# The weight stream of a transformer layer, moved in 512 KB transfers with 4 KB rows instead of 1 MB transfers with 8 KB rows

## The chip, the cores and the metric

The kernel runs on one Trainium2 chip, the same program on all 8 NeuronCores at once. Each core computes 32 of the 256 tokens and reads its own copy of all weights from HBM. The metric is the device time of the slowest core, in microseconds (us). The kernel before takes 787.61 us, the median of 3 runs (787.51 to 788.34).

A core has a tensor engine (PE for the matmuls, PEld for its weight loads), a vector engine (DVE), a scalar engine (ACT), GpSimd (POOL) and a sync engine (SP), which here does nothing but issue transfers. Transfers run on 16 DMA engines of the core. A transfer is cut into packets, one for each contiguous row.

## The reference

One layer of a transformer, in float32, for 256 tokens of width 2048. Three kinds of attention are computed from one input projection, mixed through gates, projected and normalised; behind that stands a layer that picks 128 experts for each token out of 16384 and mixes their rows:

```python
h = x @ w_in[l]
a_q, a_k, a_v, b_q, b_kv, b_g, m_q, merge = jnp.split(h, split_at, axis=-1)
o_a = diff_attention(...)      # 8 heads, two softmaxes each
o_b = nsa_attention(...)       # 16 heads, compressed, selected and window branch
o_m = memory_attention(...)    # 4 heads over 256 memory tokens
branches = jnp.stack([o_a, o_b, o_m], axis=2)
up = jnp.einsum('btnc,ncd->btnd', branches, w_branch[l])
y = jnp.sum(gates * up, axis=2) @ w_out[l]
x = layer_norm(ALPHA * x + y, ln1_g[l], ln1_b[l])
x = layer_norm(ALPHA * x + peer_ffn(x, ...), ln2_g[l], ln2_b[l])
```

In `peer_ffn` each token's experts are rows of two tables, `peer_u` and `peer_v`, of 2048 floats (8 KB) each: first the dot product of the token with each u row, then a weighted sum of the v rows.

## The kernel before

**The stream.** All dense weights are packed on the host into one array `stream` of 176 slots (`SLOTS`). A slot is 128 partitions by 2048 floats (`HW`), thus 8 KB for a partition and 1 MB in all. In SBUF there is a ring of 8 such slots (`RING`, the tile `raw_ring`). The table `STREAM` (lines 66 to 88) fixes the order of the slots, and the tensor engine uses them up in just that order. When a slot's last matmul is done it raises the semaphore `s_used` by one. SP walks through the slots in a loop (line 349): from the ninth on it waits until the slot 8 places back is used, and then issues the transfer of the next one into its place (line 353). So there are never more than 8 slots on their way or waiting to be used.

**Who waits for a landed slot.** Each place of the ring has a semaphore `s_ring`, which a finished transfer raises by 16 (one for each DMA engine). The tensor engine waits for it in `landed` (line 609) before the matmuls of a "light" slot: these multiply the core's own 32 tokens (the groups of L619, L676, L721, L827 and L968). 28 of the slots are "heavy": keys and values of all 256 tokens. For these ACT waits in `high` (line 404), rounds the slot to a high part in two halves (L398, output `high_weights`), POOL subtracts to get the low part (L370, output `low_ring`), and the tensor engine does three times as many matmuls (L657 and L660). PE, ACT and POOL hold nothing that is timed otherwise than by these semaphores.

**The phases.** Up to some 410 us heavy and light slots alternate. Then come light slots alone (the projections, then the queries of the expert layer, L968), until 580 us. From 576 us on GpSimd fetches the rows of the experts by indirect transfers (line 384): 32 for the u table, each used by one vector instruction (L1241), and 32 for the v table, each used by matmuls of L984. Each of them is 128 rows of 8 KB. They go through a queue of their own (q0); SP's transfers are q1, ACT's q10. ACT issues few: three at the start, 24 small copies that lay out a bias table (line 420), and four of late constants (line 560).

**Where the data come from.** `kernel` builds `stream` on the host (line 1296) by stacking the slots, each `[128, 2048]`, so a slot is 1 MB of contiguous HBM and a partition's row 8 KB of it.

Of the kernel before, what the change touches and what calls it, by code (L numbers as in the profile page):

```python
# [32 lines left out]
P = 128  # L33
# [26 lines left out]
RING = 8  # L60
SCRATCH = 4096
HW = 2048
# [16 lines left out]
STREAM = []  # L79
# [9 lines left out]
SLOT = {x: n for n, x in enumerate(STREAM)}  # L89
SLOTS = len(STREAM)  # L90
HEAVY = [x for x in STREAM if x[0] in ("k_diff", "k_nsa", "v")]
# [33 lines left out]
def build(nc, x_t, packed, x_own, mem_t, stream, gate_lam, onehot_tab, keys_t, ln_params, band_id, u_tab, v_tab, out):  # L125
    ctx = ExitStack()
    with ctx:
        def sem(name):
            return ctx.enter_context(nc.semaphore(name))
# [3 lines left out]
        def place(name, dt, first, end):  # L133
            return first, end, nc.alloc_sbuf_tensor_at(name, [P, end - first], dt, offset=floor + 4 * first)


        parts = [place("raw_ring", F32, O_RING, O_XT), place("work", F32, O_XT, O_M1), place("main", F32, O_M1, SB)]
# [3 lines left out]
        def cut(pieces, off, n, height):  # L141
            first, _, tensor = next(x for x in pieces if x[0] <= off and off + n <= x[1])
            return tensor[0:height, off - first:off - first + n]
# [3 lines left out]
        def at(off, n, height=P):  # L147
            return cut(parts, off, n, height)
# [4 lines left out]
        ring = [at(O_RING + s * HW, HW) for s in range(RING)]  # L153
# [126 lines left out]
        s_ring = [sem(f"weights_landed_{s}") for s in range(RING)]  # L280
# [58 lines left out]
        def used_by(name, i):  # L339

            return SLOT[name, i] + 1

        @block.sync
        def _(sp):
            for q in range(2):
                part = slice(q * 2048, (q + 1) * 2048)
                sp.dma_start(xt[:, part], x_t[:, part]).then_inc(s_xt[q], 16)
            sp.dma_start(packed_sb, packed).then_inc(s_pack, 16)
            for n in range(SLOTS):
                if n >= RING:  # L350

                    sp.wait_ge(s_used, n - RING + 1)
                sp.dma_start(ring[n % RING], stream[n]).then_inc(s_ring[n % RING], 16)  # L353
            sp.wait_ge(s_norm, 2)
            sp.dma_start(out, final).then_inc(s_out, 16)
            sp.wait_ge(s_out, 16)
# [31 lines left out]
        def _(act):  # L388
# [8 lines left out]
            def copy(dst, src, **kw):  # L397
                return act.activation(dst, src, ACT.Copy, **kw)  # L398
# [5 lines left out]
            def high(n):  # L404

                slot = SLOT[HEAVY[n]] % RING
                act.wait_ge(s_ring[slot], 16 * (SLOT[HEAVY[n]] // RING + 1))
                for h in range(2):
                    part = slice(h * (HW // 2), (h + 1) * (HW // 2))

                    if n and h == 0:
                        act.wait_ge(s_half, n)
                    elif n:
                        act.wait_ge(s_used, used_by(*HEAVY[n - 1]))
                    copy(w_hi[:, part], ring[slot][:, part]).then_inc(s_hi, 1)
# [13 lines left out]
            for q in range(4):  # L429
                part = slice(q * 1024, (q + 1) * 1024)  # L430
                act.wait_ge(s_xt[q // 2], 16)
                copy(x_hi[:, part], xt[:, part]).then_inc(s_xhi, 1)
            high(0)
            for n in range(3):
                high(n + 1)
                key_copy(n)
# [6 lines left out]
            act.wait_ge(s_gl, 1)  # L443
            act.activation(gates.rearrange("p b g -> p (b g)"), ps[:, 6, 0:12], ACT.Sigmoid).then_inc(s_gates, 1)
            high(4)
            key_copy(3)
            act.wait_ge(s_rowc, 1)
# [160 lines left out]
        def _(pe):  # L608
            def landed(name, i):

                n = SLOT[name, i]
                pe.wait_ge(s_ring[n % RING], 16 * (n // RING + 1))
                return ring[n % RING]

            def bands(name, i, bank, rows_t, first, final):

                w = landed(name, i)
                for j in range(BANDS):
                    last = pe.matmul(ps[ROWS * j:ROWS * (j + 1), bank, :], rows_t, w[:, BAND * j:BAND * (j + 1)],  # L619
                                     start=first, stop=final)  # L620
                last.then_inc(s_used, 1)
# [4 lines left out]
            def keys_of_all(name, i, bank):  # L626
                w = landed(name, i).rearrange("p (c n) -> p c n", c=DC)
                for c in range(DC):
                    last = pe.matmul(ps[:, bank, 0:T], w[:, c, :], xt[:, c, :], start=c == 0, stop=c == DC - 1)
                last.then_inc(s_used, 1)  # L630
# [37 lines left out]
            for n in range(12):  # L668
                for name, i in LIGHT_1[n]:
                    if name != "q_mem":  # L670
                        own(name, i, 1 if name == "q" else 0)
                    else:
                        w = landed("q_mem", i).rearrange("p (c n) -> p c n", c=2)
                        for c in range(2):
                            for j in range(BANDS):
                                last = pe.matmul(ps[ROWS * j:ROWS * (j + 1), 4, 0:M_DH], xq[:, 2 * i + c, :],  # L676
                                                 w[:, c, M_DH * j:M_DH * (j + 1)], start=i + c == 0, stop=i == 7 and c == 1)
                        last.then_inc(s_used, 1)
# [35 lines left out]
            for i in range(8):  # L714
                heavy(*HEAVY_2[i])
                for name, k in LIGHT_2[i]:
                    if name == "wk_mem":
                        n, dd = k // 2, k % 2
# [158 lines left out]
            for i in range(5, 8):  # L877
# [5 lines left out]
                if i == 6:  # L883
                    pe.wait_ge(s_dptc, 1)
                    for q in range(2):
                        for j in range(BANDS):
                            h = 4 * q + j
# [469 lines left out]
```

## Time and profile before

| | |
|---|---|
| median of 3 runs | 787.61 us |
| the profiled execution | 788.2 us |
| its span on the slowest core (core 6) | 786.3 us (all cores 781.2 to 786.3) |
| busy: PE, DVE, ACT, POOL | 484.0, 154.4, 113.7, 223.9 us |
| moved by the core's DMA engines | 259.96 MB, mean 331 GB/s |
| of these through SP's queue | 187.57 MB |

The span runs from the first to the last instruction; the 1.9 us between it and the execution's time lie around it. A share of the DMA engines is the time in which their packets were on their way, over 16 times the stretch; because packet times are sampled where they begin, it can stand a little over 1.00 in a short stretch. "Released by" tells which event ended an engine's wait.

### The profile page before, as it was taken

The page shows a single profiled execution, that of the slowest core. Times are in us where ns is not written, and L with a number is a line of the kernel's source. Part 1 is how long each engine was busy: PE and PEld are TensorE (multiplying, and loading weights), DVE is VectorE, ACT ScalarE, POOL GpSimd, SP SyncE. Part 2 cuts the span into 40 slices and gives each one's busy share as a digit, 9 for nine tenths or more (in the row PEclk, how much of TensorE's full clock was granted, in tenths as well). Part 3 has the DMA queues.
Part 4 walks back from the last instruction along what each step waited for, and adds up shares of the span by engine and source line. Part 5 has one row for each costly group of instructions (what it writes and reads, how often), then busy time and mean ns, then how long its engine had stood idle before and what let it go on. Part 6 is the DMA issues. An engine that isn't in the chain of part 4 may idle for free.

```text
span 786.3 us, 7501 instructions; the slowest of 8 cores (781.2 to 786.3 us)
## 1 busy us (share of the span) xinstructions
PE 484.0 (62%) x3279; PEld 251.7 (32%) x3279; DVE 154.4 (20%) x273; ACT 113.7 (14%) x186; POOL 223.9 (28%) x127
## 2 busy tenths in 40 slices
PE   0397778778877959968498577566640000156655
PEld 0176655657654635535264011002210000000000
DVE  1100101000101081100121000001249978500001
ACT  1113211122221241110433000001010000000000
POOL 0124242436242233222240000000066857332200
PEclk9999899999999989989699556656655555555555
DMA  8999999999999999999989999999989999999995
GB/s 262 344 336 332 346 340 332 349 341 341 338 340 338 324 345 338 340 338 341 339 296 335 342 345 335 336 343 342 328 279 330 340 339 345 335 335 343 339 335 198
DMA packets 36957, 259.96 MB, mean 331 GB/s; under 512 B 4371, under 2 KB 5176, under 8 KB 5688
## 3 DMA queue, kind: packets, MB, share of 16 engines
q1 hardware_dynamic: 25920, 187.57, 70.4%
q0 software_dynamic: 9216, 67.11, 25.1%
q10 hardware_dynamic: 1788, 4.80, 1.9%
q8 instruction: 26, 0.43, 0.2%
q14 instruction: 7, 0.06, 0.0%
HBM read 258.41 MB, written 0.26 MB: 329 GB/s over the span
## 4 chain that ended last, share of the span: by engine, by line
DMA 66%; PE 19%; POOL 7%; ACT 2%; DVE 2%; SPq 2%; issue 1%; POOLq 0%; ACTq 0%
DMA raw_ring<-in_stream 48%; DMA raw_ring<-in_v_tab,work 14%; PE ps L660 7%; PE ps L657 6%; DMA raw_ring<-in_u_tab,work 4%; POOL low_ring L370 4%; PE ps L619 3%; ACT high_weights L398 2%; POOL raw_ring L384 2%; SPq L353 1%; PE ps L827 1%; PE ps L739 1%; POOL main L384 1%; PE ps L984 1%; DVE main L1241 1%
## 5 line engine op out<-in xcount | busy, mean ns | idle before, releaser
L370 POOL TENSOR_TENSOR low_ring<-raw_ring,high_weights 128x1024 fp32r<-128x1024 f32 x56 | 131.4, 2366 | 278.9 <-ACT high_weights L398 278.9
L619 PE MATMUL ps<-raw_ring,main 128*32 128x512 f32 x832 | 128.7, 724 | 39.2 <-DMA raw_ring<-in_stream 38.0
L660 PE MATMUL ps<-split_x,high_weights 128*128 128x256 f32 x512 | 104.8, 306 | 39.5 <-POOL low_ring L370 39.5
L984 PE MATMUL ps<-raw_ring,main 128*32 128x512 f32 x176 | 42.4, 1058 | 123.1 <-DVE main L1245 99.6
L660 PEld LDWEIGHTS ps<-split_x,high_weights 128*128 128x128 f32 x512 | 88.9, 213 | 53.0 <-issue 50.8
L398 ACT ACTIVATE high_weights<-raw_ring 128x1024 fp32r<-128x1024 f32 x56 | 56.4, 1050 | 267.5 <-DMA raw_ring<-in_stream 259.1
L660 PE MATMUL ps<-split_x,low_ring 128*128 128x256 f32 x256 | 77.4, 302 | 0.0
L657 PE MATMUL ps<-high_weights,split_x 128*128 128x512 f32 x192 | 59.4, 435 | 25.7 <-POOL low_ring L370 25.7
L384 POOL DMA_INDIRECT main<-in_u_tab,work x9 | 16.6, 1850 | 170.8 <-DVE work L1225 162.8
L619 PEld LDWEIGHTS ps<-raw_ring,main 128*32 128x32 f32 x832 | 21.4, 117 | 114.8 <-DMA raw_ring<-in_stream 79.8
L984 PEld LDWEIGHTS ps<-raw_ring,main 128*32 128x32 f32 x176 | 4.4, 140 | 159.9 <-DVE main L1245 100.0
L660 PEld LDWEIGHTS ps<-split_x,low_ring 128*128 128x128 f32 x256 | 54.3, 212 | 0.0
L657 PEld LDWEIGHTS ps<-high_weights,split_x 128*128 128x128 f32 x192 | 39.6, 211 | 40.1 <-POOL low_ring L370 16.0
L398 ACT ACTIVATE main<-ps 128x256 f32<-128x256 f32 (+4 forms) x64 | 24.9, 418 | 122.0 <-PE ps L634 35.5
L384 POOL DMA_INDIRECT raw_ring<-in_v_tab,work x22 | 30.4, 1382 | 40.8 <-PE ps L984 29.6
L1241 DVE CUSTOM_DVE_ANT_0 main<-raw_ring,main 128x2048 f32<-128x2048 f32 x17 | 39.0, 2292 | 7.8 <-DMA raw_ring<-in_u_tab,work 6.5
L968 PE MATMUL ps<-raw_ring,main 128*32 128x256 f32 x256 | 26.1, 562 | 13.1 <-DMA raw_ring<-in_stream 13.1
L657 PE MATMUL ps<-low_ring,split_x 128*128 128x512 f32 x96 | 32.1, 418 | 0.0
L1167 DVE SCALAR_TENSOR_TENSOR main<-main,ps 128x512 f32<-128x512 f32 x2 | 1.4, 686 | 146.6 <-PE ps L984 97.2
L384 POOL DMA_INDIRECT raw_ring<-in_u_tab,work x17 | 25.6, 1505 | 6.6 <-issue 4.6
L676 PE MATMUL ps<-raw_ring,main 128*32 128x256 f32 x128 | 9.7, 445 | 26.2 <-DMA raw_ring<-in_stream 26.2
L582 ACT ACTIVATE main<-main 128x512 f32<-128x512 f32 x2 | 1.4, 722 | 147.7 <-DVE main L1170 147.7
(176 smaller groups left out, 359.9 us busy)
## 6 DMA issues: line engine op xcount, KB each, us to landing
raw_ring<-in_stream SPq DMA_DIRECT2D x176, 1024.0 KB, 19.8
work<-in_x_t SPq DMA_DIRECT2D x2, 1024.0 KB, 13.5
main<-in_mem_t ACTq DMA_DIRECT2D x1, 2048.0 KB, 19.2
main<-in_keys_t ACTq DMA_DIRECT2D x1, 1024.0 KB
main<-main ACTq DMA_DIRECT2D x24, 32.0 KB, 7.1
main<-in_packed SPq DMA_DIRECT2D x1, 631.0 KB, 20.3
main<-in_gate_lam ACTq DMA_DIRECT2D x1, 512.0 KB, 9.2
raw_ring<-in_v_tab,work POOLq DMA_INDIRECT x22, 38.2
```

The costliest lines, as they stand in the source:

```text
L353: sp.dma_start(ring[n % RING], stream[n]).then_inc(s_ring[n % RING], 16)
L370: pool.tensor_tensor(ring_lo[slot][:, part], ring[slot][:, part], w_hi[:, part].bitcast(F32), ALU.subtract).then_inc(s_split, 1)
L384: pool.indirect_dma_start(nest[m % NEST], None, table, bass.IndirectOffsetOnAxis(ap=pick_u[:, m % PICKS:m % PICKS + 1], axis=0)).then_inc( ...
L398: return act.activation(dst, src, ACT.Copy, **kw)
L619: last = pe.matmul(ps[ROWS * j:ROWS * (j + 1), bank, :], rows_t, w[:, BAND * j:BAND * (j + 1)], start=first, stop=final)
L657: last = pe.matmul(ps[:, 2 + t, :], x[:, 4 * (i % 4) + c, t * P:(t + 1) * P], w[:, c, :], start=first and i % 4 + c == 0, stop=final and i ...
L660: last = pe.matmul(ps[:, 2 + at_n % 2, 0:T], w[:, c, :], x[:, c, :], start=first and c == 0, stop=final and c == DC - 1)
L676: last = pe.matmul(ps[ROWS * j:ROWS * (j + 1), 4, 0:M_DH], xq[:, 2 * i + c, :], w[:, c, M_DH * j:M_DH * (j + 1)], start=i + c == 0, stop=i ...
L739: last = pe.matmul(ps[:, 4, 0:T], r_t[:, c, :], memt[:, c, :], start=c == 0, stop=c == DC - 1)
L968: last = pe.matmul(ps[ROWS * j:ROWS * (j + 1), 1 + h, 0:T], rows_of[:, c % 4, c // 4, :], w[:, k, T * j:T * (j + 1)], start=c == 0, stop=c ...
L984: last = pe.matmul(ps[ROWS * j:ROWS * (j + 1), 0, :], spread[:, m, :], nest[g % NEST][:, BAND * j:BAND * (j + 1)], start=m == 0, stop=m == ...
L1241: dve.tensor_tensor_reduce(dot_out, nest[m % NEST], x_rep, 1.0, 0.0, ALU.mult, ALU.add, hidden[:, m:m + 1]).then_inc(s_dot, 1)
```

## The change

SP issues two transfers for each slot where it issued one. Each carries half the columns of the slot for all 128 partitions: 1024 floats, a row of 4 KB, 512 KB in all. On the host the stream is laid out as `[slot, half, 128, 1024]`, so that each half is 512 KB of contiguous HBM. Both halves raise the same semaphore by 16, and whoever waited for 16 for each round of the ring now waits for 32. The waits of SP, the order of the slots, the ring, and every instruction of the other engines stay as they are.

```diff
             for n in range(SLOTS):
                 if n >= RING:
 
                     sp.wait_ge(s_used, n - RING + 1)
-                sp.dma_start(ring[n % RING], stream[n]).then_inc(s_ring[n % RING], 16)
+                for h in range(2):
+                    sp.dma_start(ring[n % RING][:, h * (HW // 2):(h + 1) * (HW // 2)],
+                                 stream[n, h]).then_inc(s_ring[n % RING], 16)
...
             def high(n):
                 slot = SLOT[HEAVY[n]] % RING
-                act.wait_ge(s_ring[slot], 16 * (SLOT[HEAVY[n]] // RING + 1))
+                act.wait_ge(s_ring[slot], 32 * (SLOT[HEAVY[n]] // RING + 1))
...
             def landed(name, i):
                 n = SLOT[name, i]
-                pe.wait_ge(s_ring[n % RING], 16 * (n // RING + 1))
+                pe.wait_ge(s_ring[n % RING], 32 * (n // RING + 1))
...
-    stream = np.stack([parts[name][i] for name, i in STREAM])
+    stream = np.stack([parts[name][i].reshape(P, 2, HW // 2).transpose(1, 0, 2) for name, i in STREAM])
```

On SP, the only engine whose instructions change, the whole program reads so before (-) and after (+); a line is a run of equal transfers, with the tile written, the source, the shape and the count:

```order
 L347 DMA work<-in_x_t 128x2048 x2
 L348 DMA main<-in_packed 128x1262
-L353 DMA raw_ring<-in_stream 128x2048 x176
-L355 DMA out<-main 128x512
+L354 DMA raw_ring<-in_stream 128x1024 x352
+L357 DMA out<-main 128x512
 L127 UNCONDITIONAL_BRANCH
```

Nothing moved past anything else: 176 transfers of 128x2048 became 352 of 128x1024 in the same place.

## Rows read from the trace of the kernel before

**Rows 1.** The page, 40 equal slices of 19.66 us: busy tenths, then GB/s.
```profile
DMA  8999999999999999999989999999989999999995
GB/s 262 344 336 332 346 340 332 349 341 341 338 340 338 324 345 338 340 338 341 339 296 335 342 345 335 336 343 342 328 279 330 340 339 345 335 335 343 339 335 198
```

**Rows 2.** The page, the chain that ended last, by engine and by line.
```profile
DMA 66%; PE 19%; POOL 7%; ACT 2%; DVE 2%; SPq 2%; issue 1%; POOLq 0%; ACTq 0%
DMA raw_ring<-in_stream 48%; DMA raw_ring<-in_v_tab,work 14%; PE ps L660 7%; PE ps L657 6%; DMA raw_ring<-in_u_tab,work 4%; POOL low_ring L370 4%; PE ps L619 3%; ACT high_weights L398 2%; POOL raw_ring L384 2%; SPq L353 1%; PE ps L827 1%; PE ps L739 1%; POOL main L384 1%; PE ps L984 1%; DVE main L1241 1%
```

**Rows 3.** Stretches: start and end, length, busy us per engine, clock, DMA share, GB/s.
```profile
20.00:556.00 536.00, 402.79 (x2851) 237.95 (x2855) 57.19 (x127) 101.64 (x168) 131.39 (x56) 0.85 1.00 338
600.00:640.00 40.00, 0.00 (x0) 0.00 (x0) 36.52 (x33) 0.00 (x0) 33.40 (x17) 0.50 0.99 343
```

**Rows 4.** The chain in order of time: start us, length us, what.
```profile
55.92 16.33 DMA raw_ring<-in_stream
72.27 1.06 ACT high_weights L398
73.34 0.07 issue
73.41 2.38 POOL low_ring L370
75.79 0.14 issue
75.92 6.00 PE ps L660 x48
81.94 15.20 DMA raw_ring<-in_stream
```

**Rows 5.** The page, DMA queues: packets, MB, share of 16 engines' span.
```profile
q1 hardware_dynamic: 25920, 187.57, 70.4%
...
q10 hardware_dynamic: 1788, 4.80, 1.9%
```

**Rows 6.** Stretches of cores 2 and 3, the same columns as rows 3.
```profile
core 2: us, PE busy (x) PEld busy (x) DVE busy (x) ACT busy (x) POOL busy (x), PEclk, DMA share, GB/s
...
572.00:576.00 4.00, 2.61 (x24) 0.99 (x28) 0.78 (x3) 0.00 (x0) 2.26 (x3) 0.50 0.21 88
...
core 3: us, PE busy (x) PEld busy (x) DVE busy (x) ACT busy (x) POOL busy (x), PEclk, DMA share, GB/s
...
572.00:576.00 4.00, 2.37 (x21) 0.80 (x25) 0.00 (x0) 0.00 (x0) 2.96 (x4) 0.50 0.94 367
576.00:580.00 4.00, 1.50 (x16) 0.39 (x8) 0.00 (x0) 0.00 (x0) 3.15 (x4) 0.50 1.02 401
```

**Rows 7.** Stretches of cores 6 and 7, the same columns as rows 3.
```profile
core 6: us, PE busy (x) PEld busy (x) DVE busy (x) ACT busy (x) POOL busy (x), PEclk, DMA share, GB/s
...
572.00:576.00 4.00, 2.44 (x24) 0.59 (x16) 1.83 (x5) 0.00 (x0) 1.44 (x2) 0.50 0.50 211
576.00:580.00 4.00, 3.39 (x32) 1.20 (x32) 0.00 (x0) 0.00 (x0) 3.08 (x4) 0.50 0.69 223
...
core 7: us, PE busy (x) PEld busy (x) DVE busy (x) ACT busy (x) POOL busy (x), PEclk, DMA share, GB/s
...
576.00:580.00 4.00, 2.17 (x35) 1.22 (x34) 0.00 (x0) 0.77 (x2) 3.19 (x4) 0.91 1.00 408
```

**Rows 8.** The instructions of line 353: ns min/median/max, first and last start us.
```profile
L353 SPq DMA_DIRECT2D raw_ring<-in_stream x176: 327/328/6599, 2.1 to 557.1; - x176
...
DMA to landing us min/median/max: 8.7/19.8/36.7
```

**Rows 9.** The chain at the start: the stream's seventh issue on SP.
```profile
6.64 6.60 SPq L353
```

**Rows 10.** The instructions of line 420, the same columns as rows 8.
```profile
L420 ACTq DMA_DIRECT2D main<-main x24: 509/612/712, 110.0 to 176.3; - x24
```

## The prediction

> **What bounds the kernel now.** I read the slices first. The DMA engines are busy nine tenths or more in 36 of 40, and the rate lies between 324 and 349 GB/s in all but four of them, whatever the compute engines do [rows 1]. Then the chain: 66% of the span is spent in transfers, 48% in those of the weight stream, 19% on the tensor engine [rows 2]. Then the stretch in which the stream alone feeds the core, 20 to 556 us: DMA share 1.00, 338 GB/s, while PE is busy for 403 of 536 us [rows 3]. In order of time a step of the chain looks like this: a slot is released at 55.92, its next content lands 16.33 us later, ACT, POOL and PE take 1.06, 2.38 and 6.00 us, the slot is released at 81.94 [rows 4]. Those 16 us are no latency of one transfer: at 338 GB/s a slot of 1.05 MB needs 3.1 us, so some five slots stand ahead of it in the queue. The queue is never empty in this stretch, and the end is set by bytes over rate: 536 us x 338 GB/s = 181 MB. A change that leaves the bytes alone and keeps the queue filled can change the time only through the rate.
>
> **What the rate depends on.** The packets first. 176 slots make 176 x 128 = 22,528 packets of 8 KB and 16 more per transfer for the semaphore, 2,816; the few others of this queue bring it to the 25,920 counted [rows 5]. So a row is one packet today (nothing cuts it smaller already) and the change does make them smaller. Next, who holds the rate at 340. The engines can do more: core 7 moved 408 GB/s at share 1.00 from 576 to 580 us, while core 6 had a share of 0.69 [rows 7]; core 3 moved 367 and then 401 just as core 2 stood nearly still (share 0.21, 88 GB/s) [rows 6]. A core gets 400 or more when a neighbour pauses, and 338 to 343 when all stream. It isn't the pattern of addresses either: the u rows, fetched from scattered places, run at 343, the contiguous stream at 338 [rows 3]. I read this as a supply shared between cores, some 17% below what a core's engines can take (340 against 408).
>
> **The change part by part.**
>
> 1. Packets. 22,528 data packets become 45,056, and the 2,816 semaphore packets double: 25,344 more. Their fixed price from the queues: q1 spent 70.4% of 16 x 786.3 = 12,581 us, 8,857 us, for 187.57 MB, thus 47.2 us a MB. q10 carried 4.80 MB, which at that price is 227 us, but took 1.9%, 239 us; the 12 us left over 1,788 packets are 7 ns each [rows 5]. (The share is rounded to 0.1%, which leaves 3 to 10 ns; some of q10's copies are between places in SBUF, which makes this rough.) 25,344 x 7 ns over 16 engines = 11.1 us, with ends of 4.8 and 15.8. That is the price if nothing hides it. What hides it is the engines' waiting for the supply: an engine that could do 408 is granted 340, so of a mean packet (8,857 us / 25,920 = 342 ns) some 57 ns is waiting, and 7 or 14 ns more of its own work fits in. The cover isn't perfect, since a gap on one engine is only filled if another has a read to put there. I take a quarter of the price as exposed: 2.8 us. The quarter is a choice, nearest to the rows 6 and 7, by which a neighbour's gap is taken up almost whole; the ends are 0 and 15.8.
>
> 2. Issues on SP. The median issue takes 328 ns [rows 8]; 176 more are 58 us of SP's time over 555 us, in which SP otherwise only waits. But SP can't put any number of transfers on the queue: with two of x, one of constants and six of the stream ahead, the seventh of the stream held SP for 6.60 us [rows 9]. Later, with at most eight transfers on their way, the issues show no such stall (median 328, minimum 327 ns [rows 8]). I expect room for about nine transfers, so of 16 halves only nine at a time will be in the queue, and SP will spend its time inside the issue and not in the wait for `s_used`. Nine halves are 4.7 MB, or 14 us of work at 338 GB/s. Cost: nothing, as long as the queue isn't empty; a released slot lands as early as before, since the order is the same and the bytes ahead of it too. If one issue took as long as it takes to run dry, the price would be the gap, but the smallest time from issue to landing is 8.7 us today [rows 8], and a refill of 0.33 us fits in it. In the other direction there is nothing to gain.
>
> 3. Waits. The 32 instead of 16 in `high` and `landed` cost no instruction. A slot is complete when the second half is; as the two stand one behind the other on the same 16 engines, that is when it was complete before, but for one more semaphore packet (7 ns). Nobody starts on the first half, so no work comes earlier.
>
> 4. Other traffic. Expert rows go over q0 with 8 KB packets as before; from 580 us nothing is left of the stream. That part, 200 us, stays as it is.
>
> Sum: 788.2 us of the profiled execution + 2.8 + 0 + 0 = 791.0. The median shown lies 0.6 us lower, so 790.4; I say 790.
>
> Against the change speaks the Trainium skill, "DMA: Bandwidth & Descriptors", section "Rules for kernel authors": at least 1 MiB per DMA for maximum bandwidth, where its section "Anatomy of one DMA" gives about 2.0 us of fixed time to each transfer. Taken one by one, 176 more transfers would be 352 us by that page; here transfers overlap (share 1.00 over 536 us [rows 3]) and the trace gives no sign that a transfer's fixed time is paid in the queue.
>
> **The rivals.**
>
> A. The rate rises. Smaller packets mix more evenly between the engines and cores that share the supply, fewer engines starve behind another's long read, and the mean goes up. For it: the rate isn't fixed, slices with the same traffic reach 346 to 349, others 324 to 332 [rows 1]. Against it: scattered rows and contiguous ones of the same size differ by 1.5% only [rows 3], which hints that order matters little. If the stream ran at 346 where it runs at 338, the 536 us would be 524, less 12.4; at 349 less 16.9. I take 776 (788 - 12), down to 771. The same page of the Trainium skill, section "iDMA fabric", has a load stream in 4 KiB rows on both cores of a pair at about 702 GB/s in total, 351 a core; by that figure the stretch would be an estimated 516 us and the kernel 768. No run here has shown 4 KB rows, and this is why I give the case a real chance.
>
> B. The rate falls by the whole price of the packets: the gaps aren't filled. This is the other side taken to its end: 788.2 + 11.1 = 799, up to 804. For it: an engine whose packets aren't held up pays its gap in full, and nothing in the rows says how many are held up. Against it: the neighbours' gaps that were filled [rows 6, 7]. It decides from the point where more than half of the fixed price shows, 794.
>
> C. The full queue holds up ACT. If a stalled issue on SP also blocks ACT's issues, the 24 small copies of 612 ns each [rows 10] could take 1.5 us each (a half's 3.1 / 2), four after each of six heavy slots: 24 x 0.9 = 22 us more on ACT, 3.6 us for each heavy slot in a period of 12 to 13 us. Step by step of the chain ACT, POOL and PE take 9.5 us of it [rows 4], so about 0.5 us could stick each time at most, 3 us in all: 793. Only this with a step 1 at 2.8.
>
> **How the numbers follow.** What this kernel's measurement can tell from no change is about 0.2%, 1.6 us: 786.0 to 789.2. The forecast (supply bound, a small part of the gaps shows, 787 to 793) gets 0.52, A 0.30, B 0.14, C 0.04. The forecast's own range straddles the line: 0.24 of it within 0.2% and 0.28 slower. Of A I count 0.29 as faster, the rest within. That makes faster 0.29, within 0.25, slower 0.46. For the range I leave out the upper half of B and the far end of A: 773 to 800. The forecast's own range is 787 to 793.
>
> **What would show it.** Right: q1 has 51,264 packets and nearly the same MB; the rate in 20 to 556 us is 336 to 338 with share 1.00; the median from issue to landing falls from 19.8 to 12 to 15 us and the issues on SP grow beyond 1 us; the last L968 ends within 3 us of today. A would show as 343 or more over the whole stretch, B as 333 or less, both with share 1.00. Step 2 is wrong if the share in that stretch falls below 0.99, or if SP's issues stay at 328 ns. C would show in L420's issues above 1 us. The whole is wrong if the rate moves in the expert part too, where nothing was changed.

## The result, and the profile after

The changed kernel takes 799.23 us, the median of 4 runs (799.04 to 799.39), beside 787.98 us for the kernel before in the same series. The ratio is 1.0145, with a 95% interval of 1.0122 to 1.0167: 11 us slower, between 10 and 13. The forecast was 790, with a range of 773 to 800. Single executions of a kernel can fall into a slower state; the ratios leave those out, and for the run of 970 us below, where only one of six executions was free of it, no ratio is given.

The page of the changed kernel (rates and DMA share in 40 slices of 19.9 us, then packets, MB and share of each queue), which answers to [rows 1] and [rows 5]:

```profile
span 797.4 us, 7677 instructions; the slowest of 8 cores (792.2 to 797.4 us)
...
DMA  9999999999999999999999999999999999999994
GB/s 271 340 335 320 337 329 336 337 336 336 331 332 329 332 329 338 306 336 333 326 314 343 324 336 341 316 343 322 337 307 339 343 338 344 321 342 345 337 336 145
...
q1 hardware_dynamic: 51264, 187.58, 71.1%
q0 software_dynamic: 9216, 67.11, 24.9%
q10 hardware_dynamic: 1788, 4.80, 2.0%
```

The bytes are the same, the packets of the stream's queue have doubled to 51,264. The engines are as busy as can be, more than before (39 slices at nine tenths against 36), and yet the rate is lower. By stretches (start and end, length, busy us by engine, clock, DMA share, GB/s; answering [rows 3]):

```profile
20.00:556.00 536.00, 423.42 (x2803) 250.28 (x2807) 57.84 (x127) 101.62 (x168) 131.56 (x56) 0.79 1.00 331
600.00:640.00 40.00, 0.00 (x0) 0.00 (x0) 37.36 (x63) 2.60 (x3) 24.37 (x12) 0.50 1.00 341
```

The stream runs at 331 GB/s at share 1.00 where it ran at 338; the expert rows, whose packets are unchanged, run at 341 where they ran at 343. So the loss is in the stream, and not in a queue that ran empty. Before, the queue spent 70.4% of 12,581 us, 8,857 us; now 71.1% of 16 x 797.4 = 12,758 us, 9,071 us. The 214 us more over 25,344 more packets are 8.4 ns for each, and 13.4 us for each of 16 engines.

SP's issues (ns min/median/max), which answer to [rows 8], and the ACT copies, which answer to [rows 10]:

```profile
L354 SPq DMA_DIRECT2D raw_ring<-in_stream x352: 327/667/6412, 2.1 to 571.1; - x176
...
DMA to landing us min/median/max: 4.8/15.8/26.2
...
L422 ACTq DMA_DIRECT2D main<-main x24: 509/612/711, 111.2 to 178.0; - x24
```

SP is now held in its issues, but only to a median of 667 ns, and ACT's issues don't notice it. The last stream slot is multiplied at 596.0 us on the slowest core (start of the last L970; before, the last L968 began at 579.8), 16 us later, though the whole is only 11 us later. Where the rest went shows further down.

### The profile page after: what moved, and what is told of

It reads as the page before. It is cut to its first block, busy times and chain, and to the rows that moved or that the text cites. A ratio compares the mean times of both kernels' runs of the same rounds, so it can differ in the third digit from the quotient of the medians.

```text
span 797.4 us, 7677 instructions; the slowest of 8 cores (792.2 to 797.4 us)
## 1 busy us (share of the span) xinstructions
PE 510.2 (64%) x3279; PEld 265.9 (33%) x3279; DVE 155.1 (19%) x273; ACT 113.8 (14%) x186; POOL 229.2 (29%) x127
## 3 DMA queue, kind: packets, MB, share of 16 engines
q1 hardware_dynamic: 51264, 187.58, 71.1%
## 4 chain that ended last, share of the span: by engine, by line
DMA 50%; PE 28%; POOL 10%; SPq 5%; ACT 3%; DVE 2%; issue 2%; POOLq 0%; DVEq 0%; ACTq 0%
DMA raw_ring<-in_stream 36%; DMA raw_ring<-in_v_tab,work 14%; PE ps L659 8%; PE ps L662 7%; PE ps L621 5%; SPq L354 5%; POOL raw_ring L386 4%; POOL low_ring L372 3%; ACT high_weights L400 2%; POOL main L386 2%; PE ps L636 1%; PE ps L741 1%; PE ps L775 1%; POOL work L386 1%; PE ps L829 1%
## 5 line engine op out<-in xcount | busy, mean ns | idle before, releaser
L621 PE MATMUL ps<-raw_ring,main 128*32 128x512 f32 x832 | 135.7, 763 | 34.6 <-DMA raw_ring<-in_stream 33.3
L662 PE MATMUL ps<-split_x,high_weights 128*128 128x256 f32 x512 | 107.2, 311 | 38.7 <-POOL low_ring L372 38.7
L986 PE MATMUL ps<-raw_ring,main 128*32 128x512 f32 x176 | 42.6, 1061 | 117.7 <-DVE main L1247 94.2
L662 PEld LDWEIGHTS ps<-split_x,high_weights 128*128 128x128 f32 x512 | 90.9, 218 | 52.3 <-issue 48.9
L659 PE MATMUL ps<-high_weights,split_x 128*128 128x512 f32 x192 | 63.8, 462 | 18.0 <-POOL low_ring L372 18.0
L659 PEld LDWEIGHTS ps<-high_weights,split_x 128*128 128x128 f32 x192 | 43.3, 231 | 33.9 <-issue 16.7
L970 PE MATMUL ps<-raw_ring,main 128*32 128x256 f32 x256 | 26.7, 571 | 18.7 <-DMA raw_ring<-in_stream 18.7
L659 PE MATMUL ps<-low_ring,split_x 128*128 128x512 f32 x96 | 35.4, 455 | 0.0
L659 PEld LDWEIGHTS ps<-low_ring,split_x 128*128 128x128 f32 x96 | 22.0, 229 | 4.8
## 6 DMA issues: line engine op xcount, KB each, us to landing
raw_ring<-in_stream SPq DMA_DIRECT2D x352, 512.0 KB, 15.8
```

The lines of the kernel that those rows point to most:

```text
L659: last = pe.matmul(ps[:, 2 + t, :], x[:, 4 * (i % 4) + c, t * P:(t + 1) * P], w[:, c, :], start=first and i % 4 + c == 0, stop=final and i ...
L662: last = pe.matmul(ps[:, 2 + at_n % 2, 0:T], w[:, c, :], x[:, c, :], start=first and c == 0, stop=final and c == DC - 1)
L970: last = pe.matmul(ps[ROWS * j:ROWS * (j + 1), 1 + h, 0:T], rows_of[:, c % 4, c // 4, :], w[:, k, T * j:T * (j + 1)], start=c == 0, stop=c ...
L986: last = pe.matmul(ps[ROWS * j:ROWS * (j + 1), 0, :], spread[:, m, :], nest[g % NEST][:, BAND * j:BAND * (j + 1)], start=m == 0, stop=m == ...
```

## The experiments

Each run stands beside runs of the kernel before on the same chip; chips differ (the kernel before took 782 to 797 us in these series), so the ratios are what can be compared.

**Is it the rows or the number of transfers?** First run: one transfer per slot as before, but in 4 KB rows.

```diff
-                sp.dma_start(ring[n % RING], stream[n]).then_inc(s_ring[n % RING], 16)
+                sp.dma_start(ring[n % RING].rearrange("p (h m) -> p h m", h=2),
+                             stream[n].rearrange("h p m -> p h m")).then_inc(s_ring[n % RING], 16)
```

> One transfer of 1 MB for each slot, as before the change, but cut into 4 KB rows (two for each partition, from the changed kernel's layout in HBM). Theory 'packet': the 11 us lost are the fixed time of the 22,528 packets added, some 8 ns each over 16 engines, paid in full; then this kernel is as slow as the changed one but for the semaphore packets, 797 to 799 us (before 788, changed 799). Theory 'transfer': the loss comes from twice the transfers and the queue that holds SP up; then it is back at 788 to 789.

Measured: 794.19 against 782.39 us, ratio 1.0147 (1.0130 to 1.0164), the same as the changed kernel's 1.0145. The number of transfers isn't needed for the loss.

Second run: two transfers per slot with 8 KB rows, the lower and the upper 64 partitions.

```diff
+                for h in range(2):
+                    sp.dma_start(ring[n % RING][64 * h:64 * (h + 1), :],
+                                 stream[n][64 * h:64 * (h + 1), :]).then_inc(s_ring[n % RING], 16)
```

> Two transfers of 512 KB for each slot, as in the changed kernel, but each takes 64 of the 128 partitions, so the rows stay at 8 KB. Theory 'packet': only 2,816 semaphore packets are added, 1.2 us or so, thus 788.5 to 790 us. Theory 'transfer': 799, as the changed kernel.

Measured: 970.33 us (949.43 to 988.14) against 782.39, which neither theory had. The run doesn't decide the question, because it changed something else:

```profile
20.00:556.00 536.00, 345.35 (x2226) 236.06 (x2226) 43.95 (x93) 81.79 (x127) 122.77 (x53) 0.77 1.02 238
```

The engines are busy throughout and move 238 GB/s. q1's share is 79.1% of a span of 985.2 us for 28,736 packets: 16 x 985.2 x 0.791 / 28,736 = 434 ns each, where it was 342 ns. So the same question was asked again, with the even partitions in the first transfer and the odd ones in the second (`ring[n % RING][h::2, :]` from `stream[n, h]`, each 512 KB of contiguous HBM):

> Two transfers of 512 KB for each slot with rows of 8 KB, as in the run with halves of the partitions, but the first takes the even partitions and the second the odd ones, each from 512 KB of contiguous HBM, so that each transfer writes all over SBUF. Theory 'packet': only the 2,816 semaphore packets are added, 8 ns each over 16 engines, 1.4 us, so 0.2% over the kernel before of the same call. Theory 'transfer': 1.4% over it. Theory 'where it writes' for the run at 970 us: its packets took 495 ns because 64 neighbouring partitions share too few ways into SBUF; then here they are back at 385 ns.

Measured: 784.78 against 784.60 us, ratio 1.0002 (0.9989 to 1.0015).

```profile
q1 hardware_dynamic: 28736, 187.58, 70.3%
...
L354 SPq DMA_DIRECT2D raw_ring<-in_stream x352: 471/582/2702, 2.1 to 555.3; - x176
```

As many transfers as in the changed kernel, the same length of queue, SP held in its issues in the same way, and no loss. With the first run this settles it: the rows cost the time, the transfers don't. It also shows that the 970 us came from which partitions a transfer writes to, since each transfer of both runs reads 512 KB of contiguous HBM. The Trainium skill says of this, "SBUF — State Buffer", section "Door 1: The DMA port swizzle", that partitions 0 to 63 reach only half of the 16 ports into SBUF; that agrees with 238 GB/s against 338 in kind, though not as a factor of two.

**Is it a fixed price per packet, and does it hide?** Rows of 2 KB and 1 KB, one transfer per slot (the first run's edit with `h=4` and `h=8`):

> One transfer of 1 MB for each slot in 2 KB rows, four for each partition. Theory 'packet' with a fixed price: 67,584 packets more than before at 8 ns over 16 engines are 34 us, thus 820 to 824 us. Theory 'part of the price hides in the wait for HBM': the smaller the rows, the lower the demand and the more is seen or hidden in another proportion than three to one; clearly under 815 would say so. Theory 'transfer': 788.

Measured: 818.30 against 782.39 us, ratio 1.0450 (1.0433 to 1.0467).

> One transfer of 1 MB for each slot in 1 KB rows, eight for each partition. Theory 'packet paid in full, whatever the wait for HBM': 157,696 more packets at 8 ns over 16 engines are 79 us, ratio 1.10. Theory 'hidden once the engines' own demand comes near what HBM grants': eight packets of 46 ns are 368 ns, which is 356 GB/s, hardly over the 340 granted, so the time held up at HBM should shrink; ratio 1.06 or less.

Measured: 872.24 against 784.60 us, ratio 1.1109 (1.1091 to 1.1127).

The queue rows of the two, 2 KB and then 1 KB:

```profile
q1 hardware_dynamic: 93504, 187.57, 71.8%
```

```profile
q1 hardware_dynamic: 183616, 187.57, 71.5%
```

| rows | packets more than before | time more | ns a packet, over 16 engines |
|---|---|---|---|
| 4 KB, two transfers | 25,344 | 0.0145 x 788.0 = 11.4 us | 7.2 |
| 4 KB, one transfer | 22,528 | 0.0147 x 782.4 = 11.5 us | 8.2 |
| 2 KB | 67,584 | 0.0450 x 782.4 = 35.2 us | 8.3 |
| 1 KB | 157,696 | 0.1109 x 784.6 = 87.0 us | 8.8 |

It is nearly a straight line: every packet costs 7 to 9 ns, and nearly all of it shows in the kernel's time. If the gaps had gone into the engines' waiting for the supply, the price would have started low. It doesn't, even where it should hide best. The queue's own time agrees: with 1 KB rows 71.5% of 16 x 882.1 us is 10,091 us, 1,234 more than before, 7.8 ns a packet; with 2 KB rows 71.8% of 16 x 817.3 is 9,389, 532 more, 7.9 ns. The 8.8 of the last row holds something else too. The page of that run (an execution of 884 us, 12 above the median) shows the engines partly idle in slices 32 and 33, where the stream ends, for which the last experiments below have a cause:

```profile
DMA  9999999999999999999999999999999639999996
```

The kept traces also hold the time of every single packet, and these show why nothing hides. Stream packets that began between 20 and 556 us, all cores:

| rows | median ns | mean ns | mean less median, for each 8 KB |
|---|---|---|---|
| 8 KB (before) | 309 | 383.8 | 75 |
| 4 KB (changed kernel) | 159 | 196.4 | 75 |
| 2 KB | 84 | 102.2 | 73 |
| 1 KB | 46 | 55.17 | 73 |

The median shows the packet's own time: cutting 8 KB in two makes it 2 x 159 - 309 = 9 ns longer. What packets wait beyond that stays at 73 to 75 ns for each 8 KB, however small the rows. And before the change 65% of the packets took at most 314 ns: these waited for nothing, so they had no wait in which a gap could vanish.

**Is the layout in HBM a cost?** The changed kernel's transfers, read from the old layout (`stream[n][:, part]`, row pitch 8 KB):

> Two transfers of 512 KB with 4 KB rows as in the changed kernel, but read out of the old layout in HBM, where a partition's two halves lie side by side (row pitch 8 KB). Theory 'packet': the layout is no matter, 799 us. Theory 'HBM order' (the new layout reads HBM in a worse order): back towards 788. If the strided reading is itself worse, above 801.

Measured: 806.13 against 782.39 us, ratio 1.0292 (1.0265 to 1.0319). So the new layout isn't what costs the 11 us; reading 4 KB pieces out of 8 KB rows costs as much again. The page of this run shows where a part of it lies (the slices of the whole span):

```profile
DMA  8999999999999999999999999999979999999995
GB/s 261 293 312 327 320 322 326 329 336 335 299 330 330 335 333 326 328 323 334 341 317 304 331 334 339 334 337 329 332 278 320 336 345 351 324 341 347 344 338 214
```

The second and third slices move 293 and 312 GB/s, where the changed kernel has 340 and 335; that is 4 us. Slices 5 to 8 are lower too (320 to 329 against 329 to 337), and in the thirtieth the engines stand idle for a while. Why the old layout is slower, at the start above all, was not followed up.

**Do larger rows gain what smaller ones lose?** Two slots in one transfer of 2 MB, in 16 KB rows:

```diff
-            for n in range(SLOTS):
-                    sp.wait_ge(s_used, n - RING + 1)
-                sp.dma_start(ring[n % RING], stream[n]).then_inc(s_ring[n % RING], 16)
+            for n in range(0, SLOTS, 2):
+                    sp.wait_ge(s_used, n - RING + 2)
+                sp.dma_start(at(O_RING + n % RING * HW, 2 * HW), stream[n // 2]).then_inc(s_ring[n % RING // 2], 16)
```

> Two slots in one transfer of 2 MB with rows of 16 KB; SP waits until both slots of a pair are used, and a slot has landed when its pair has. Theory 'packet': 11,264 data packets and 1,408 semaphore packets less, at 8 ns over 16 engines 6.3 us less, so 0.8% under the kernel before of the same call (ratio 0.992). Against it: the ring has only four places, and where PE lags (before, 360 to 440 us) the queue can run empty; then the gain is gone, ratio 1.00 or above, with a DMA share under 0.97 in the stream.

Measured: 793.21 against 784.60 us, ratio 1.0112 (1.0086 to 1.0138), slower. Its slowest core, in two stretches:

```profile
440.00:540.00 100.00, 56.34 (x258) 11.90 (x258) 5.89 (x11) 4.44 (x9) 0.00 (x0) 0.65 1.00 344
280.00:400.00 120.00, 89.47 (x547) 53.37 (x549) 21.39 (x56) 25.47 (x47) 28.04 (x12) 0.86 0.97 318
```

Where only light slots are left it streams at 344, at share 1.00. Between 280 and 400 us, where heavy slots are late, it moves 318 at share 0.97. I read this as a ring of four places that releases too coarsely, which calls for pairs only in the late stretch. From the last heavy slot on 46 slots went in 23 transfers, the last 8 singly:

> As before the change up to the last heavy slot; then 46 slots come as 23 transfers of 2 MB with 16 KB rows, and the last 8 slots singly again. Theory 'packet': 23 x 144 = 3,312 packets less, 1.7 us less in a stretch in which PE is never late, so nothing stands against it as it did with pairs throughout (1.011): ratio 0.998. Theory 'coarse ring costs at any place': above 1.002.

Measured: 784.88 against 785.32 us, ratio 0.9991 (0.9980 to 1.0001). And with pairs to the very end:

> Rows of 16 KB, two slots to a transfer, from the last heavy slot to the end of the stream (27 transfers, the last 8 slots among them). Theory 'packet': 27 x 144 = 3,888 packets less, 2.0 us, ratio 0.9975, and larger packets get more of the engines against the gathers. Against it: the last pair lands as one, so the tensor engine has 2.4 us more to do after the last landing; ratio 1.000 or above if that decides.

Measured: 797.73 against 796.54 us, ratio 1.0011 (0.9991 to 1.0031). The coarse ring costs nothing that can be seen in the late stretch, but the 1.7 to 2.0 us of gain are not to be seen either. The first interval just reaches the 0.998 expected, the second excludes its 0.9975. The packet times of the run in pairs throughout say that there is nothing to gain: a 16 KB packet takes 769 ns in the mean (20 to 556 us, all cores), twice the 384 of an 8 KB one. No version here clearly beats the kernel before.

**Does it matter where in the stream the small packets are?** 1 KB rows for 8 slots alone, once for the last 8, once for 8 in the middle:

```diff
+                if n >= SLOTS - 8:      # the other run: the slots w_out 0 to 7
+                    src = bass.AP(src.tensor, src.offset, [[256, P], [P * 256, 8], [1, 256]])
+                    dst = dst.rearrange("p (h m) -> p h m", h=8)
```

> As before the change, but the last 8 slots of the stream (the second half of the expert queries) come in 1 KB rows: 8 x 896 = 7,168 more packets. At 8 ns over 16 engines, as the runs with the whole stream in small rows showed, that is 3.6 us of DMA time. Theory 'the gap takes it': while the tensor engine works off the last slots and the first picks are made, the DMA engines stand idle for some 2 to 3 us (share 0.86 from 556 to 580 us); more DMA time there fills the gap, ratio 1.000 to 1.002. Theory 'paid everywhere': ratio 1.0046.

> As the run before it, but the 8 slots in 1 KB rows are eight in the middle of the stretch in which the DMA engines are never idle (w_out 0 to 7). Both theories expect 3.6 us over the kernel before, ratio 1.0046; it is the measure for the other.

Measured: in the middle 790.02 against 785.32 us, ratio 1.0054 (1.0034 to 1.0073), which holds the 1.0046 expected. At the end 799.26 us, ratio 1.0178 (1.0156 to 1.0200): 14 us for 7,168 packets. Neither theory had this. The tensor engine's last slots, in order of time (start, length, engine, line, in brackets the idle time before and its releaser):

```profile
568.68 1.94 PE L972 MATMUL ps<-raw_ring,main 128*32 128x256 f32 x16 [1.46 <-DMA raw_ring<-in_stream]
576.88 1.94 PE L972 MATMUL ps<-raw_ring,main 128*32 128x256 f32 x16 [6.26 <-DMA raw_ring<-in_stream]
605.14 1.93 PE L972 MATMUL ps<-raw_ring,main 128*32 128x256 f32 x16 [26.33 <-DMA raw_ring<-in_stream]
```

and GpSimd's issues of the expert rows, with the DMA engines behind them:

```profile
577.50 0.94 POOL L388 DMA_INDIRECT raw_ring<-in_u_tab,work  x1 [0.27 <-issue]
581.55 0.94 POOL L388 DMA_INDIRECT raw_ring<-in_u_tab,work  x1 [3.12 <-remote]
607.38 0.93 POOL L388 DMA_INDIRECT raw_ring<-in_u_tab,work  x1 [24.89 <-PE ps L972]
```

```profile
596.00:600.00 4.00, 0.00 (x0) 0.00 (x0) 0.00 (x0) 0.00 (x0) 0.00 (x0) 0.50 1.01 352
...
608.00:620.00 12.00, 1.35 (x18) 0.59 (x16) 8.81 (x38) 2.76 (x5) 0.31 (x1) 0.50 0.41 141
620.00:640.00 20.00, 0.00 (x0) 0.00 (x0) 18.81 (x18) 0.81 (x1) 15.62 (x7) 0.50 0.66 212
```

The tensor engine waits 26 us for the last slot of the stream, while the engines move 352 GB/s: the bytes go to the expert rows. The packets of this core show how. From 588 to 604 us it began 665 packets of expert rows and only 33 of the stream, and half of these 33 began 0.35 us behind the one before, which is one stream packet of 1 KB (46 ns) and one gather packet of 8 KB (307 ns at the shortest). So the two queues take turns packet by packet, and 1 KB of the stream goes for 8 KB of the gathers. 33 turns in 16 us are about what one engine makes (an estimate from the 0.35 us and from longer waits between): the others had finished their part, and a slot has landed only with its last engine's part. The second head's picks need that last slot and hold up everything behind, and then the engines stand partly idle (share 0.41 and 0.66 from 608 to 640 us). This profile is of the fastest of the five executions, 794.0 us; the others took 798 to 801.

The Trainium skill states the turn by packets, "DMA: Bandwidth & Descriptors", section "Queues, rings and completion order". Its packet typically holds 9 to 17 descriptors; here the turn is one row against one row, by the 0.35 us.

Does the changed kernel pay for this as well? Its 4 KB packets meet the gathers too: on its slowest core no two of the last ten 4 KB stream packets begin less than 0.35 us apart, and the commonest distance is 0.46 us, one of 159 and one of 307 ns, where they began 0.16 us apart just before. 4 KB rows in all but the last 8 slots:

> One transfer of 1 MB in 4 KB rows for each slot, but for the last 8 slots, which keep rows of 8 KB. With 4 KB rows throughout the ratio was 1.0147. Theory 'packet alone': the last 8 slots are 1,024 packets of the 22,528, so ratio 1.0140. Theory 'small packets lose against the gathers': where the stream's last slots meet the gathers of the expert rows on the same DMA engines, the queues take turns by packets, so a stream in 4 KB packets gets a third and not half; the stream's end then comes later, and with 8 KB rows there the ratio is 1.012 or less.

Measured: 807.20 against 796.54 us, ratio 1.0132 (1.0108 to 1.0156). The interval holds both expectations, so this stays open; more than some 3 us it can't be.

## Why the forecast missed its size

**Right:** the bound. The time is set by bytes over rate, and the queue stayed full (share 1.00). The packet count came out as worked out, 51,264. The fixed price, worked out from [rows 5] as 7 ns a packet with ends of 3 and 10, measured 7 to 9; in full, 11.1 us, it is nearly the 11.4 that the kernel lost. That 7 came so near is in part luck, as it is the small rest of two large numbers. The waits and ACT's issues cost nothing (612 ns before and after), and the rate of the expert rows stood still.

**Wrong: how much of the price is hidden (step 1).** I took a quarter as exposed, 2.8 us, and put 790 on it; nearly the whole shows. The measured 799.23 lies outside the forecast's own 787 to 793. The wide range of 773 to 800 holds it by 0.8 us, and only because it takes in the lower half of rival B; that is no merit of the forecast's mechanism. The argument was that engines granted 340 of a possible 408 GB/s wait anyway, so that some nanoseconds more vanish in the wait. [Rows 6] and [rows 7] do show that a core goes faster when a neighbour pauses for microseconds. They don't show that a gap of 8 ns on one engine is used by another, and the straight line down to 1 KB rows says that it isn't: the time for a packet is the time for its bytes, plus a fixed part, plus a wait that grows with the bytes (73 to 75 ns for 8 KB) and doesn't shrink when the engine asks for less. The 57 ns of waiting were moreover an average, laid on every packet; 65% of the packets had none. Both stood in the trace of the kernel before, the second in its stream packets, the price itself in ACT's: the median of those of 4 KB is 159 ns and of those of 8 KB 309, thus 9 ns for a cut. I had the number that would have warned me: q10's leftover in [rows 5] was measured in the same running kernel, so it was already a price after any hiding. Taking a quarter of it discounted it twice. Rival B, at 799, gave the time, and its sign, 333 GB/s or less at share 1.00, is what came (331); it had 0.14.

**Wrong in size: SP's issues (step 2).** SP was held up, but its median issue is 667 ns and not over 1 us, and 15.8 us from issue to landing is just above the 12 to 15 expected. The verdict, no cost, was right; the alternate partitions (ratio 1.0002) show it by themselves.

**Missed: the end of the stream (step 4).** I wrote that nothing of the stream is left from 580 us and looked no further at the crossing with the gathers. Two things happen there. Before, the DMA engines stood partly idle where the stream ran out and the first expert rows came (share 0.50 and 0.69 in the two stretches of core 6 in [rows 7]); the stretch from 540 to 600 us had a share of 0.93 to 0.98, by core. In the changed kernel it is 0.98 to 1.00, since a slower stream reaches over the time in which the first picks are made. That gave back some 60 us x (0.99 - 0.95) = 2 us, which fits the 13.4 us of added DMA time that became 11.4 in the kernel; no run isolates it. The last slot itself came 16 us later, not within the 3 us of the forecast, but on the slowest core 2.5 MB of expert rows were moved ahead of the stream's last packet, where it was 0.2 MB before. At 341 GB/s these are some 7 us of work that was no longer to be done behind it. Against the gain stands the turn by packets, which favours the gathers; how much of the 11.4 us it is was not settled.

**Rival A** (a higher rate, 776) fell: no slice of the changed kernel is above 345, and the mean is 331. The 702 GB/s that the Trainium skill, "DMA: Bandwidth & Descriptors", section "iDMA fabric", has for 4 KiB rows on a pair are 351 a core; this kernel did not reach that with 4 KB rows over the stretch from 20 to 556 us (331, and 333 with one transfer for each slot), nor with larger ones (344 in the late stretch, in pairs). **Rival C** fell with ACT's 612 ns. The rule of 1 MiB per transfer, from the same page's "Rules for kernel authors", doesn't hold for a queue that is kept full: 512 KB with 8 KB rows cost nothing. The 2.0 us of fixed time that the prediction set beside it, from "Anatomy of one DMA", are stated there for transfers issued from GpSimd; the prediction applied them to SP's.

## What to carry to other kernels

When the DMA engines are the bound, count packets, not transfers: price each at what small packets leave over in the same trace (here 7 to 9 ns), divide by the engines, and expect to pay it in full, even though the engines seem to wait for the supply. Keep rows at 8 KB or more, but expect no gain beyond, and choose the number of transfers by what else it serves, as long as each writes to partitions all over SBUF. Where two queues meet on the path to the end, the one with the small packets loses, and a few of them there can cost several times what they cost elsewhere.

## What the runs showed that I had not expected

- A transfer to the lower or upper 64 partitions moved 238 GB/s instead of 338 (970 us for the kernel), while one to the even or odd partitions ran at full rate (ratio 1.0002).
- Eight slots in 1 KB rows cost 4 us in the middle of the stream and 14 us at its end.
- Rows of 16 KB gave no gain that could be measured (0.9991, 1.0011), although the line from 1 to 8 KB would give 0.2%. The packets agree (769 ns for 16 KB, twice the 384 for 8 KB): the packet price ends at 8 KB rows here; why is open.
- In the changed kernel's profile the cores of die 1 have a lower granted clock (0.698, against 0.751 before) and yet end no later (793.8 against 795.5 us for die 0): with DMA as the bound the tensor engine's clock doesn't decide.
